# Expert gates scattered by accumulating indirect transfers instead of one-hot products

**Profiler page.** How to read it: one execution, slowest core, us unless ns; L and a number is a source line. 1 busy time by engine, 2 the same in 40 slices (tenths; PEclk the granted TensorE clock), 3 DMA queues, 4 the chain that set the end, 5 groups by cost and what they waited for, 6 DMA issues and landing times. The chain is left out here.

```text
span 4100.5 us, 73515 instructions
## 1 busy us (share of the span) xinstructions
PE 3892.5 (95%) x26757; PEld 3653.1 (89%) x26757; DVE 2723.9 (66%) x4932; ACT 1169.2 (29%) x1573; POOL 597.0 (15%) x591
## 2 busy tenths in 40 slices
PE   8878879999999999999998977999999999999998
PEld 8764779999999998999988577999999999899997
DVE  3633367877776337877776946787777624788887
ACT  2211232233333322222213433233333322222222
POOL 0002000000000015444420000000000003544441
PEclk9978899999999999999998998999999999999999
DMA  3146323335455659988962013333554566999984
GB/s 115 47 163 239 116 96 103 119 129 188 146 168 174 195 170 258 267 259 253 265 179 86 18 52 106 103 124 137 175 169 155 172 204 191 265 264 254 269 264 128
DMA packets 297808, 695.32 MB, mean 170 GB/s; under 512 B 44033, under 2 KB 136322, under 8 KB 297282
## 3 DMA queue, kind: packets, MB, share of 16 engines
q1 hardware_dynamic: 255682, 596.88, 45.4%
q0 software_dynamic: 41984, 96.63, 8.8%
HBM read 559.66 MB, written 133.14 MB: 169 GB/s over the span
## 5 line engine op out<-in xcount | busy, mean ns | idle before, releaser
L1699 PE MATMUL ps<-peer_x_then_r_xh,experts_ul 128*128 128x260 f32 x4096 | 1164.9, 284 | 0.0
L1700 PE MATMUL ps<-experts_over_x_xl,experts_uh 128*128 128x260 f32 x4096 | 1154.8, 282 | 0.0
L1701 PE MATMUL ps<-peer_x_then_r_xh,experts_uh 128*128 128x260 f32 x4096 | 1153.6, 282 | 0.0
L1901 DVE TENSOR_TENSOR experts_ul<-experts_u,experts_uh 128x1024 fp32r<-128x1024 f32 x512 | 626.7, 1224 | 575.2 <-ACT experts_uh L1798 572.8
L1798 ACT ACTIVATE experts_uh<-experts_u 128x1024 fp32r<-128x1024 f32 x512 | 540.9, 1057 | 972.1 <-PE ps L1765 612.9
L1699 PEld LDWEIGHTS ps<-peer_x_then_r_xh,experts_ul 128*128 128x128 f32 x4096 | 771.8, 188 | 0.0
L1701 PEld LDWEIGHTS ps<-peer_x_then_r_xh,experts_uh 128*128 128x128 f32 x4096 | 770.0, 188 | 0.0
L1700 PEld LDWEIGHTS ps<-experts_over_x_xl,experts_uh 128*128 128x128 f32 x4096 | 769.8, 188 | 0.0
L1763 PE MATMUL ps<-experts_over_a_ah,experts_ul 128*128 128x448 f32 x2048 | 751.8, 367 | 7.9 <-DVE experts_over_a_al L2097 7.9
L1764 PE MATMUL ps<-experts_over_a_al,experts_uh 128*128 128x448 f32 x2048 | 751.0, 367 | 0.0
L1765 PE MATMUL ps<-experts_over_a_ah,experts_uh 128*128 128x448 f32 x2048 | 750.9, 367 | 0.0
(11 more groups left out here) (365 smaller groups left out, 5031.9 us busy)
## 6 DMA issues: line engine op xcount, KB each, us to landing
experts_u<-peer_u SPq DMA_DIRECT2D x256, 512.0 KB, 3.5
experts_u<-peer_v SPq DMA_DIRECT2D x256, 512.0 KB, 5.2
hidden<-experts_act SPq DMA_DIRECT2D x256, 260.0 KB, 2.1
gates<-experts_over_b_g SPq DMA_DIRECT2D x112, 512.0 KB, 2.9
experts_act<-hidden SPq DMA_DIRECT2D x256, 224.0 KB, 6.4
experts_over_b_g<-gates SPq DMA_DIRECT2D x64, 512.0 KB, 6.8
experts_over_b_g<-gates SPq DMA_DIRECT2D x64, 384.0 KB, 5.4
mla_ct<-cache POOLq DMA_DIRECT2D x64, 320.0 KB, 6.9
```

Source lines behind the costliest of these rows:

```text
L1699: pe.matmul(o, ul[:, b % 4, c], xh[:, c, h, 0:TH], start=(c == 0), stop=False)
L1700: pe.matmul(o, uh[:, b % 4, c], xl[:, c, h, 0:TH], start=False, stop=False)
L1701: mm = pe.matmul(o, uh[:, b % 4, c], xh[:, c, h, 0:TH], start=False, stop=(c == KC - 1))
L1901: v.tensor_tensor(ul[:, b % 4], u[:, b % 2], uh[:, b % 4].bitcast(F32), ALU.subtract).then_inc(split_done, 1)
```

**Starting point.**

- Time, median of 3 runs: 4104.84 us (4101.99 to 4111.02)
- Span of the profiled execution: 4100.5 us
- Mean granted TensorE clock: 0.972
- TensorE busy: 3892.5 us, 95%
- VectorE busy: 2723.9 us, 66%
- ScalarE busy: 1169.2 us, 29%
- GpSimd busy: 597.0 us, 15%
- DMA, mean: 170 GB/s, 695.32 MB
- Hardware queue q1: 255682 packets, 596.88 MB, 45.4% of 16 engines' span
- Software queue q0: 41984 packets, 96.63 MB, 8.8%

**Reference program.**

```python
def block(xb):
    q = (xb @ w_q).reshape(blk, PEER_HEADS, 2, PEER_HALF)
    s = jnp.einsum('thpd,phkd->thpk', q, sub_keys)
    sv, si = lax.top_k(s, PEER_TOPK)
    cand = sv[:, :, 0, :, None] + sv[:, :, 1, None, :]
    cand_idx = si[:, :, 0, :, None] * N_KEYS + si[:, :, 1, None, :]
    top_s, top_pos = lax.top_k(cand.reshape(blk, PEER_HEADS, -1), PEER_TOPK)
    idx = jnp.take_along_axis(cand_idx.reshape(blk, PEER_HEADS, -1), top_pos, axis=-1)
    g = jax.nn.softmax(top_s, axis=-1)
    act = jax.nn.gelu(jnp.einsum('thkd,td->thk', u_tab[idx], xb))
    return jnp.einsum('thk,thkd->td', g * act, v_tab[idx])
```

**Change tried.** The table lies in device memory as experts by tokens, 128 x 128 x 448 float32, one for each layer. GpSimd clears it in 14 transfers of 2 MB: for layer 0 during the mixer's first projection, for layer 1 during the convolution module. In the hidden stage VectorE works out, for each token of a tile and each of its 128 picks, the pick's place in the table, and GpSimd adds a column of gates at a time (one pick of 128 tokens, 64 in the last tile) by an indirect transfer with `compute_op=ALU.add`. 16 such transfers, one head's, form a round; a round of a tile waits until the tile's round before has landed, and the rounds of neighbouring tiles alternate. GpSimd then loads the first four blocks of gates itself. The output stage loads 128 x 448 gates for each block, where it loaded those of 8 blocks at once. The choice of picks takes 8 hidden blocks for every one of the five tiles, where it took 20 for three of them. Transposes, one-hot matrices, their products, copies and stores are gone.

```diff
-QT = 32
 TD = 448
 TG = T - TD
-NQ = TD // QT
-PT = TT // QT
-BT = 8
-FIND, PLAIN, BATCHES = 16, 4, TT // BT
-PER_TILE = PLAIN + BATCHES
-ONES = FIND + 2 * BT
-LAST = (TD - (NP - 1) * TT) // BT
-TAIL = ONES + (NP - 1) * PER_TILE + PLAIN + LAST
+FIND, CHOOSE = 16, 8
+TAIL = FIND + CHOOSE * NT
 RING, LAG = 8, 4
 STARTS = tuple(t * TT for t in range(NP)) + (TD,)
-SHARES = tuple((NQ * c // 4, NQ * (c + 1) // 4) for c in range(4))
+WIDTHS = tuple(min(TT, TD - t * TT) for t in range(NP))
+ZERO, FILLS = 1024, 14
...
+class Clearing:
+
+
+    def __init__(self, stage, gates, cleared):
+        self.gates = gates.rearrange("(p n f) -> p n f", p=P, f=ZERO)
+        self.cleared = cleared
+        self.zero = stage.sb("zero", [P, ZERO])
+        self.zeroed = stage.sem("zeroed")
+
+    def begin(self, pool):
+        pool.memset(self.zero[:], 0.0).then_inc(self.zeroed, 1)
+        pool.wait_ge(self.zeroed, 1)
+
+    def part(self, pool, n):
+        w = NK * TD // ZERO // FILLS
+        pool.dma_start(self.gates[:, w * n:w * (n + 1)], bc(self.zero[:], 1, w)).then_inc(self.cleared, 16)
+
+    def end(self, pool):
+        pool.wait_ge(self.cleared, 16 * FILLS)
...
+        if clear:
+            clearing = Clearing(s, *clear)
         with s.block() as block:
+            if clear:
+                @block.gpsimd
+                def _(pool):
+                    clearing.begin(pool)
+                    for n in range(FILLS):
+                        pool.wait_ge(slab_split, n + n // 4 + 2)
+                        clearing.part(pool, n)
+                    clearing.end(pool)
...
-        linear(nc, k, "mix_in", a["w_mix"], k.x, proj, MIX, KC, arrive=arrive)
+        linear(nc, k, "mix_in", a["w_mix"], k.x, proj, MIX, KC, arrive=arrive,
+               clear=(a["gates_of"][0], a["gates_cleared"][0]))
...
-                def store_gates(piece, par, c):
-
-                    n = NG // 4
-                    if c == 0:
-                        wait(sp, g_free, 2 * PT * piece + 2 * PT + 2)
-                    sp.dma_start(gates_of[n * c:n * c + n, :, bass.ds(piece, 1)].rearrange("g j o i t -> j g (o i t)"),
-                                 g[:, par, n * GB * c:n * GB * (c + 1)].rearrange("j (g i) t -> j g (i t)", i=GB)
-                                 ).then_inc(g_stored[par], 16)
-
-                def load_gates(grp, par, c):
-
-                    q0, q1 = SHARES[c]
-                    sp.dma_start(gg[:, par, q0:q1].rearrange("j q i t -> j (q i t)"),
-                                 gates_of[bass.ds(grp, 1), :, q0:q1].rearrange("o j q i t -> (o j) (q i t)")
-                                 ).then_inc(g_landed[par], 16)
+                def load_gates(m, b):
+
+                    if not isinstance(m, int) or m >= 4:
+                        wait(sp, gated_ready, m - 3)
+                    sp.dma_start(g[:, b % 4], gates_of.rearrange("(i j t) -> i j t", i=NK, j=P)[bass.ds(m, 1)]
+                                 .rearrange("o j t -> (o j) t")).then_inc(g_landed[b % 4], 16)
...
+                def scatter(t, h):
+
+                    if h == 0:
+                        pool.wait_ge(at_ready, t + 1)
+                    else:
+                        pool.wait_ge(scattered[t], 16 * TOPK * h)
+                    for n in range(TOPK * h, TOPK * h + TOPK):
+                        pool.indirect_dma_start(
+                            out=gates_of.rearrange("(n o) -> n o", o=1),
+                            out_offset=bass.IndirectOffsetOnAxis(ap=at_gate[0:WIDTHS[t], t, n:n + 1], axis=0),
+                            in_=gate[0:WIDTHS[t], t, n:n + 1], in_offset=None, compute_op=ALU.add,
+                        ).then_inc(scattered[t], 16)
+
+                pool.wait_ge(a["gates_cleared"][layer], 16 * FILLS)
+                steps = sorted((PH * t // 2 + h + (t > 0), t, h) for t in range(NP) for h in range(PH))
+                for _, t, h in steps:
+                    scatter(t, h)
+                for t in range(NP):
+                    pool.wait_ge(scattered[t], 16 * P)
+                for b in range(4):
+                    pool.dma_start(g[:, b], gates_of.rearrange("(i j t) -> i j t", i=NK, j=P)[b]).then_inc(g_first, 16)
...
-                def turn_picks(n):
-                    pe.wait_ge(ijg_ready, n + 1)
-                    for c in range(3):
-                        mm = pe.transpose(turn[:, c], ijg[:, c], k.ident[:])
-                    mm.then_inc(turned, 1)
-
-                def gates(n, b):
-
-                    pe.wait_ge(one_ready, n + 1)
-                    for m in range(2):
-                        pe.wait_ge(g_free, 2 * n + m + 1)
-                        for e in range(4):
-                            mm = pe.matmul(k.ps[:, 4 + m, e * NK:(e + 1) * NK], onej[:, b % 2, 4 * m + e], onei[:, b % 2, 4 * m + e],
-                                           start=True, stop=True)
-                        mm.then_inc(g_ready, 1)
...
-                def copy_gates(n, b, v):
-
-                    for m in range(2):
-                        act_e.wait_ge(g_ready, 2 * n + m + 5)
-                        at = BT * (b % PT) + 4 * m
-                        act_e.activation(g[:, v % 2, :, at:at + 4], k.ps[:, 4 + m, :].rearrange("j (t i) -> j i t", t=4), ACT.Copy
-                                         ).then_inc(g_free, 1)
...
-                def one_hot(n, at, b):
-
-                    tok = slice(at, at + BT)
-                    v.wait_ge(g_ready, 2 * n + 2)
-                    v.tensor_tensor(onej[:, b % 2], bc(k.iota[:], 1, BT), bc(cols[:, 1, tok], 2, NK), ALU.is_equal)
-                    v.tensor_tensor(onei[:, b % 2], bc(k.iota[:], 1, BT), bc(cols[:, 0, tok], 2, NK), ALU.is_equal
-                                    ).then_inc(one_made, 1)
-                    wait(v, one_made, n + 1)
-                    v.tensor_tensor(onei[:, b % 2], onei[:, b % 2], bc(cols[:, 2, tok], 2, NK), ALU.mult).then_inc(one_ready, 1)
...
+                with v.Fori(0, NP) as t:
+                    def place_gates():
+                        wait(v, gate_ready, t + 1)
+                        v.tensor_scalar(at_gate[:, bass.ds(t, 1)].rearrange("t o n -> t (o n)"), pair_of[:], float(TD),
+                                        tokens[:, bass.ds(t, 1)], ALU.mult, ALU.add).then_inc(at_ready, 1)
+
+                    choose(t, place_gates)
+
+                def place_rows():
+                    v.tensor_scalar(v_idx[:], pair_of[:], float(layer * NK * P), None, ALU.add)
+                    v.wait_ge(at_ready, NP)
+                    v.tensor_scalar(pair_of[:], pair_of[:], float(T), float(TD), ALU.mult, ALU.add).then_inc(idx_made, 1)
+                    v.wait_ge(idx_made, 4)
+                    v.wait_ge(gate_ready, NT)
+                    v.tensor_scalar(h_idx[:], pair_of[:], token[:], None, ALU.add).then_inc(idx_ready, 1)
+
+                choose(NP, place_rows)
...
+                clearing.begin(pool)
+                for n in range(FILLS):
+                    pool.wait_ge(glu, min(n + 1, KC))
+                    clearing.part(pool, n)
+                clearing.end(pool)
...
+        a["gates_cleared"] = [over_layers.sem(f"gates_cleared{layer}") for layer in range(2)]
+        a["gates_of"] = [a["gates"].rearrange("g n j i t -> (g n j i t)")[0:NK * P * TD],
+                         nc.dram_tensor("gates_second", (NK * P * TD,), F32).ap()]
```

More of the change, by code:

```diff
@@ L1414, in peer_experts @@
         rows = over.row().sb("rows", [TT, RING, D])
[L1416 to L1423, removed]
+        gated = s.sb("gated", [P, TP])
+        ah = s.sb("ah", [P, 2, TP], F32R)
+        al = s.sb("al", [P, 2, TP], F32R)
         over = Overlay(nc, s, "over_b", 33280)
@@ L1470, in peer_experts @@
         exped = s.sem("exped")
[L1471 to L1479, removed]
+        gate_ready = s.sem("gate_ready")
+        at_ready = s.sem("at_ready")
+        scattered = [s.sem(f"scattered{t}") for t in range(NP)]
         idx_ready = s.sem("idx_ready")
@@ L1487, in peer_experts @@
         bank_read = s.sem("bank_read")
-        g_landed = [s.sem(f"g_landed{b}") for b in range(2)]
+        g_landed = [s.sem(f"g_landed{b}") for b in range(4)]
+        g_first = s.sem("g_first")
         hid_landed = [s.sem(f"hid_landed{b}") for b in range(4)]
@@ L1563, in plain @@
                     store(n, b)
-                with sp.Fori(FIND // 4, ONES // 4) as i:
+                with sp.Fori(FIND // 4, TAIL // 4) as i:
                     for b in range(4):
                         plain(4 * i + b, b)
[L1568 to L1586, removed]
+                PLAINS = (NK - LOAD) // 4 * 4
+                with sp.Fori(TAIL // 4, PLAINS // 4) as i:
+                    for b in range(4):
+                        plain(4 * i + b, b)
+                for n in range(PLAINS, NK):
                     if n + LOAD < NK:
@@ L1591, in _, with out @@
                     store(n, n)
[L1592 to L1597, removed]
                     if n >= NK - LOW:
```

(84 more changed lines are left out.)

82 lines of the change are left out of this document (20 added, 62 removed).

**Outcome.** Change in run time: +15.7%.

| | before | changed |
|---|---|---|
| Time, median of 4 runs | 4103.41 us (4099.95 to 4111.02) | 4746.06 us (4722.1 to 4757.55) |
| Ratio | | 1.1567, 95% interval 1.1535 to 1.1598 |
| Span of the profiled execution | 4100.5 us | 4755.9 us |

The page of the changed kernel: busy time by engine, the span in 40 slices, and three groups out of the costliest.

What follows compares the result with a forecast made beforehand. TensorE was taken to set the pace in both expert layers: 4105 - 213 (one-hot matmuls gone) + 284 (TensorE idle until the scatters end) + 15 (late slab loads) = 4191 us, with a range of 4030 to 4480 us.

Steps and rivals of the forecast that it cites:

- the price of a scatter: GpSimd's scatters in the hidden stage: 1098 ns an issue plus 0.30 us, a pitch of 1.40 us, 717 us for 512.
- The widening of the range: Scatters move 128 partitions, not 72, and add in four-byte pieces, so their price was held likelier above; range widened upward.
- the gain on TensorE: Expert layers: 1792 one-hot matmuls at 0.119 us leave TensorE's bound path, giving back about 213 us over two layers.
- the clearing: The cleared table's 2 MB writes, in stretches with DMA engines 28% busy: 15 us charged for slab loads coming late.
- The rounds: End of a layer's scatters: 15 us for the last tile's last rounds, which wait for the round before to land.
- the other outcome: Behind the last tile's choice the pitch falls to 1.25 us, time about 4037 us; chance of faster by over 0.2%: 0.26.

**Why the prediction was wrong.**

The forecast was 4191 us with 4480 us as the upper bound, and the kernel takes 4746 us. The direction and the mechanism were right, one term of the sum, the price of a scatter, was much too small, and one was missing.

- **The main cause: an accumulating indirect transfer holds GpSimd for 1.57 us instead of 1.10 us.** The step that failed priced 512 additions into the table by the plain gathers of the kernel before: 1098 ns and 0.30 us to the next, a pitch (from one issue to the next) of 1.40 us. Measured were 1573 ns, a pitch of 1.88 us. With the addition left out and nothing else changed, the mean issue fell to 1113 ns, a pitch of 1.42 us, close to the forecast, and the kernel took 4263.7 us. That is still slower than the 4092.8 us of the kernel before beside it, so the addition explains the size of the loss and not its direction. With the scatters turned into gathers an issue took 1104 ns without the addition (the kernel 4229.8 us) and 1572 ns with it (4722.5 us), so neither the direction nor device memory is the cause.
- **That term goes in full into the end.** The scatters of a layer took 806 us of issues, 155 us between them and 26 us of waits for landings, 986 us, where 717 and 15 us were forecast. The hidden blocks behind the first scatter took 1408.7 - 811.8 = 597 us, where 600 us were forecast. TensorE stood idle for 399 us a layer instead of 142 us: 514 us of the miss of 555 us, in the two layers.
- **The widening of the range looked at the lesser things.** It named 128 partitions instead of 72, and four-byte pieces. With all other compute engines idle an issue took 0.90 us without the addition and 1.54 us with it. The pieces do differ: with the addition an issue moved 128 packets on average, without it 32, for the same bytes. But halving the 128 partitions of a scatter, and with them 64 of its 144 packets, took only 0.14 us off the 1.54 us (the kernel 4692.7 us). By that price, an estimate, the packets make 0.25 us of the 0.64 us; the rest goes with the addition whatever the size, and why is not shown. The DMA engines were 20% busy under scatters with the addition and 10% under gathers with it, at the same 1.54 us, so their load does not set the pace. The Trainium skill's page "DMA: Bandwidth & Descriptors" calls the generation of descriptors "small, variable" and says that many can be emitted before the cost shows (section "Anatomy of one DMA"); as far as the number of partitions goes the trace agrees (64 more, 0.12 us), but the 0.46 us that the addition puts on the mean issue stand in no row of that table.
- **Missing: the output stage.** It was taken as unchanged, and it took 661 and 668 us instead of 638 and 627 us, 64 us in all. The change asks for each block's gates by itself and only three blocks ahead, where it was 8 blocks at once into a second buffer. Without any scatters the stages were as long (673 and 659 us). Loads of 8 blocks at once made them 632 and 631 us with pieces of 1792 bytes, and 639 and 630 us with pieces of 3584 bytes. In the whole changed kernel the grouped loads give 625 and 643 us (4703.7 us). Grouping is thus shown to help, and how is not. Without scatters and without grouping ScalarE waited for the weights of `peer_v` for 409 of 550 us, and VectorE for gates for 2.7 us: what came late was another load of the same queue. The longer lead alone is not shown to help: single blocks asked for 7 ahead gave 638 and 640 us without scatters, but 653 and 658 us with them (4738.6 us), and one stage of a kernel with the short lead took 637 us as well.
- **Right: the gain on TensorE.** 213 us were forecast for the one-hot products, and the hidden stages became 205 us shorter.
- **Too careful: the clearing.** 15 us were set aside; the first projection's matmuls ran from 11.6 to 139.8 us, where it was 11.9 to 140.4 us, although the DMA engines were fully busy at 400 GB/s. Clearing the second table cost nothing either: from the last matmul of layer 0's output stage to the first hidden one of layer 1 it is 349 us, where it was 352 us.
- **The rounds.** The Trainium skill's page "DMA: Bandwidth & Descriptors" (section "Rules for kernel authors") says that an accumulating transfer reads its destination and writes it later, so that another write in between is lost, and that one has to wait for the earlier transfer. The kernel's rounds do that. They are cheap: 26 us of 986 us, so finer ordering could not have saved the change. No run here left the waits out.

Why it was not the other outcome: it rested on a pitch of 1.25 us as soon as VectorE is quiet. Plain transfers did not have it there either: without the addition, 136 issues started in the 200 us from 1200 to 1400 us, with VectorE 21% busy, one every 1.47 us. Only in the idle stretch, with every other compute engine at rest, did they come every 1.25 us (80 in 100 us); with the addition it was 55 in the same 100 us. Where fewer scatters are issued the trade does pay: with two of the four tiles scattered and the other two made by one-hot products, no idle stretch was left, the hidden stages took 877 us instead of 937 us, and the kernel took 3980.7 us, 0.9696 (0.9678 to 0.9714) of the time before. With three tiles TensorE stood idle for 202 us a layer and the kernel took 4335.4 us.

**What to carry to other kernels.**

Price an operation that moves to another engine by that very form: adding `compute_op` to an indirect transfer of one column made the mean issue 0.46 us longer, and 1024 issues turned that into 482 us (4746.1 against 4263.7 us). Work that is moved off the busy engine is free only up to the window that the busy engine gives it, so move as much as fits (here two tiles of four; three did not fit) rather than all of it. When a load is split from groups into single blocks, look at the other loads of its queue as well, since here those came late while the bytes had not changed.

**What was not expected of the hardware.**

- An addition makes an indirect transfer dearer to issue for GpSimd, by 460 ns to device memory (1113 to 1573 ns) and by 468 ns into SBUF (1104 to 1572 ns) on average, and by 0.64 us where no other compute engine is at work (0.90 to 1.54 us), while the number of partitions counts for little (1.54 us for 128, 1.40 to 1.42 us for 64).
- It also splits the transfer: 128 packets an issue on average against 32, for the same bytes (131072 against 32768 for the 1024 scatters).
- Issues are stretched beside other work: a plain one took 0.90 us in the idle stretch and 1.14 us on average beside the hidden blocks (154.5 us of 136 issues).
- The DMA share was no measure of what the engines could move: 230 GB/s at 0.98 and 258 GB/s at 0.87 in the same stage of two kernels with the same transfers, in the second with the gates asked for earlier.
- The first projection lost nothing to 400 GB/s of transfers at a DMA share of 1.00 beside it.
